# Attention with paired branches: score matmuls issued per step, finalize in place, x loads four deep

### What does this kernel compute?

```python
h = rmsnorm(x, g_pre)                                   # x: (4, 4096, 2048) f32
q_lat, kv_lat, k_pe, gate_mla, dq, dk, dv, gate_diff = split(h @ w_in)
# latent group, 8 heads: q, k (128 + 64 rotary), v from the low-rank latents
o_mla = softmax(causal(q @ k.T * scale)) @ v
# differential group, 8 heads: two maps of head dim 64 over one v of 128
a = softmax(causal(q1 @ k1.T / 8 + alibi)) - lam * softmax(causal(q2 @ k2.T / 8 + alibi))
o_diff = rmsnorm(a @ dv, g_diff_sub) * (1 - lam_init)
mixed = concat(o_mla * silu(gate_mla), o_diff * silu(gate_diff))
out = x + rmsnorm(mixed @ w_out, g_post)
```

### What was edited?

In `attention`, the loop goes over steps, not units: the exponentials of both branches of step i, the score matmuls of both branches of step i+1, then the value and sum matmuls of both branches of step i. The look-ahead of a differential head is one step instead of three units; each branch has two score banks and three `PT` tiles of its own. `fin_diff` reads the accumulators in PSUM directly, and the norm's sum matmul, logarithm and exponential follow at once, in the tile's own place in the program. The gate and bias tiles of the differential heads get two buffers each. In `stage0`, x has four buffers instead of two; the new two lie on the second weight buffer `wg1`, so the load of the second weight group waits until `stage0` has read them.

```diff
         def stage0(goff):
+            for b_ in (Bxt[2], Bxt[3]):
+                b_.w = Bwg[1].w
+                b_.r = dict(Bwg[1].r)
             for tb in range(NBo):
-                i = cnt["blk"] % 2
-                cnt["blk"] += 1
+                i = tb % 4
+                i2 = tb % 2
...
-            units = [(idx, br) for idx in range(len(flat)) for br in range(nbr)]
-            def emit_qk(u):
-                idx, br = units[u]
+            def emit_qk(idx):
                 j, t, (kb, c0, mk) = flat[idx]
-                bank = take_bank()
-                bank_of[u] = bank
-                sch.op("pe", lambda e: qk_fn(e, br, ps[bank], kb, j, c0), ...)
+                for br in range(nbr):
+                    bank = ST[br][idx % len(ST[br])]
+                    sch.op("pe", lambda e, ...: qk_fn(e, br, ps[bank], kb, j, c0), ...)
...
-            for u in range(min(la, NU)):
-                emit_qk(u)
-            for u in range(NU):
-                emit_exp(u)
-                if u + la < NU:
-                    emit_qk(u + la)
-                emit_pv(u)
-                while pending and pending[0][0] <= u:
-                    fin_b(pending.pop(0)[1], bank_of[u])
+            for idx in range(min(la, n)):
+                emit_qk(idx)
+            for idx in range(n):
+                emit_exp(idx)
+                if idx + la < n:
+                    emit_qk(idx + la)
+                emit_pv(idx)              # on a tile's last step: fin_fn(j)
...
-                      [0, 1, 2], ..., PTm, BPTm, fin_mla, None, ..., 2)
+                      [[0, 1, 2]], ..., PTm, BPTm, fin_mla, ..., 2)
...
-            def fin_a(j, h=h, s=s):     # copies of ps[4..7], 2 reciprocals, 3 combines, Square
-            def fin_b(j, bank, h=h, s=s):  # sum matmul into a score bank, Ln, Exp, 2 multiplies
+            def fin_diff(j, h=h, s=s):
+                sch.op("dve", ... reciprocal(out=rL1[:], in_=ps[6][:]) ...)
+                sch.op("dve", ... reciprocal(out=rL2[:], in_=ps[7][:]) ...)
+                sch.op("dve", ... tensor_tensor(out=t1[:], in0=ps[4][:], in1=rL1[:], op=ALU.mult) ...)
+                sch.op("dve", ... tensor_tensor(out=t2[:], in0=ps[5][:], in1=rL2[:], op=ALU.mult) ...)
+                sch.op("dve", ... scalar_tensor_tensor(out=od[:], in0=t2[:], scalar=negl[:, 0:1], in1=t1[:], ...) ...)
+                sch.op("act", ... activation(out=sqd[:], in_=od[:], func=AF.Square) ...)
+                sch.op("pe", ... matmul(ps[6][:], lhsT=onesb[:], rhs=sqd[:], start=True, stop=True) ...)
+                sch.op("act", ... activation(out=lnd[:], in_=ps[6][:], func=AF.Ln, ...) ...)
+                sch.op("act", ... activation(out=rsd[:], in_=lnd[:], func=AF.Exp, scale=-0.5) ...)
+                sch.op("dve", ... scalar_tensor_tensor(out=ud[:], in0=od[:], scalar=gsub8[:, 0:1], in1=rsd[:], ...) ...)
+                sch.op("dve", ... tensor_tensor(out=mixT[:, 8 + h, tc], in0=ud[:], in1=gtd[s][:, tc], op=ALU.mult) ...)
...
-                      [0, 1, 2, 3], ..., PTd, BPTd, fin_a, fin_b, ..., 3, reads_exp=[Bbt[s]], defer=8)
+                      [[0, 1], [2, 3]], ..., PTd, BPTd, fin_diff, ..., 1, reads_exp=[Bbt[s]])
```

More of the change, by code:

```diff
@@ L291, in build_program @@
         xt = [s1.alloc([128, D], F32, f"xt{i}") for i in range(2)]
-        Bxt = [Buf("xt0"), Buf("xt1")]
+        wg1_off = LAT_END + 16 * Sh * 2 + 16 * 512 * 2
+        xt2, _ = ar.at(wg1_off, [128, D], F32, "xt2")
+        xt3, _ = ar.at(wg1_off + D * 4, [128, D], F32, "xt3")
+        xt += [xt2, xt3]
+        Bxt = [Buf("xt0"), Buf("xt1"), Buf("xt2"), Buf("xt3")]
         xb = [s1.alloc([128, D], BF16, f"xb{i}") for i in range(2)]
@@ L355, in stage0, with tr @@
                 sch.op("act", lambda e, i=i: e.activation(out=rsc[:, i:i + 1], in_=lnc[:, i:i + 1], func=AF.Exp, scale=-0.5), reads=[Bc], writes=[Bc])
-                sch.op("dve", lambda e, i=i: e.scalar_tensor_tensor(out=xb[i][:], in0=xt[i][:], scalar=rsc[:, i:i + 1], in1=gpre_bc[:], op0=ALU.mult, op1=ALU.mult), reads=[Bxt[i], Bc], writes=[Bxb[i]])
+                sch.op("dve", lambda e, i=i, i2=i2: e.scalar_tensor_tensor(out=xb[i2][:], in0=xt[i][:], scalar=rsc[:, i:i + 1], in1=gpre_bc[:], op0=ALU.mult, op1=ALU.mult), reads=[Bxt[i], Bc], writes=[Bxb[i2]])
                 for hb in range(2):
-                    bank = 4 + 2 * i + hb
+                    bank = 4 + 2 * i2 + hb
                     pv = ps[bank][:].bitcast(BF16).rearrange("p (c t) -> p c t", c=8)
-                    def tr(e, i=i, hb=hb, pv=pv):
+                    def tr(e, i2=i2, hb=hb, pv=pv):
                         for c in range(8):
-                            inst = e.transpose(pv[:, c, :], xb[i][:, (hb * 8 + c) * 128:(hb * 8 + c + 1) * 128], identb[:])
+                            inst = e.transpose(pv[:, c, :], xb[i2][:, (hb * 8 + c) * 128:(hb * 8 + c + 1) * 128], identb[:])
                         return inst
-                    sch.op("pe", tr, reads=[Bxb[i], Bc], writes=[psB[bank]])
+                    sch.op("pe", tr, reads=[Bxb[i2], Bc], writes=[psB[bank]])
                     dst = hT[:, hb * 8:hb * 8 + 8, tb * 128:(tb + 1) * 128]
@@ L370, in stage0 @@
                         sch.op("dve", lambda e, dst=dst, pv=pv: e.tensor_copy(out=dst, in_=pv[:, :, :]), reads=[psB[bank]], writes=[BhT[tb // 4]])
+            for b_ in (Bxt[2], Bxt[3]):
+                toks = list(b_.r.items()) + ([b_.w] if b_.w is not None else [])
+                for k_, v_ in toks:
+                    if Bwg[1].r.get(k_, 0) < v_:
+                        Bwg[1].r[k_] = v_
         def load_group(slot, pieces):
@@ L491, in build_program @@
             groups = stage1_groups(goff, own)
+            gslot[0] = 0
             slots = []
@@ L529, in col_groups, with attention @@
             return res
-        def attention(nbr, qk_fn, v_fn, exp_args_fn, gw, STpool, Obank_fn, Lbank_fn, PT, BPT, fin_a, fin_b, reads_qk, reads_v, la, reads_exp=(), defer=6):
+        def attention(nbr, qk_fn, v_fn, exp_args_fn, gw, ST, Obank_fn, Lbank_fn, PT, BPT, fin_fn, reads_qk, reads_v, la, reads_exp=()):
             flat = [(j, t, stp) for j, st in enumerate(steps_by_tile) for t, stp in enumerate(st)]
-            units = [(idx, br) for idx in range(len(flat)) for br in range(nbr)]
[L534 to L542, removed]
-            def emit_qk(u):
-                idx, br = units[u]
-                j, t, (kb, c0, mk) = flat[idx]
-                bank = take_bank()
-                bank_of[u] = bank
-                sch.op("pe", lambda e: qk_fn(e, br, ps[bank], kb, j, c0), reads=reads_qk, writes=[psB[bank]])
-            def emit_exp(u):
-                idx, br = units[u]
-                j, t, (kb, c0, mk) = flat[idx]
[L554 to L567, removed]
@@ new lines, in attention, with emit_exp @@
+            n = len(flat)
+            def emit_qk(idx):
+                j, t, (kb, c0, mk) = flat[idx]
+                for br in range(nbr):
+                    bank = ST[br][idx % len(ST[br])]
+                    sch.op("pe", lambda e, br=br, bank=bank, kb=kb, j=j, c0=c0: qk_fn(e, br, ps[bank], kb, j, c0), reads=reads_qk, writes=[psB[bank]])
+            def emit_exp(idx):
+                j, t, (kb, c0, mk) = flat[idx]
+                for br in range(nbr):
+                    bank = ST[br][idx % len(ST[br])]
+                    pi = idx % len(PT[br])
+                    for (b0, b1) in col_groups(c0, gw):
+                        cs = slice(b0 * 128, b1 * 128)
+                        kw = exp_args_fn(kb, (4 * j + b0) // gw)
+                        sch.op("act", lambda e, bank=bank, br=br, pi=pi, cs=cs, kw=kw: e.activation(out=PT[br][pi][:, cs], in_=ps[bank][:, cs], func=AF.Exp, **kw),
+                               reads=[psB[bank], Bc] + list(reads_exp), writes=[BPT[br][pi]])
+                    if mk is not None:
+                        cs = slice(c0 * 128, (c0 + 1) * 128)
+                        sch.op("dve", lambda e, br=br, pi=pi, cs=cs, mk=mk: e.tensor_tensor(out=PT[br][pi][:, cs], in0=PT[br][pi][:, cs], in1=masksb[:, mk, :], op=ALU.mult),
+                               reads=[Bc], writes=[BPT[br][pi]])
@@ L568, in emit_pv @@
+            def emit_pv(idx):
                 j, t, (kb, c0, mk) = flat[idx]
@@ L571, in emit_pv, with f @@
                 cs = slice(c0 * 128, 512)
[L572 to L583, removed]
-            for u in range(min(la, NU)):
-                emit_qk(u)
-            for u in range(NU):
-                emit_exp(u)
-                if u + la < NU:
-                    emit_qk(u + la)
-                emit_pv(u)
-                while pending and pending[0][0] <= u:
-                    fin_b(pending.pop(0)[1], bank_of[u])
-            while pending:
-                fin_b(pending.pop(0)[1], bank_of[NU - 1])
+                for br in range(nbr):
+                    pi = idx % len(PT[br])
+                    ob = Obank_fn(br, j)
+                    lbk = Lbank_fn(br, j)
```

(65 more changed lines are left out.)

### What did one profiled run look like?

How to read it: one execution, slowest core, us unless ns; L and a number is a source line. 1 busy time by engine, 2 the same in 40 slices (tenths; PEclk the granted TensorE clock), 3 DMA queues, 4 the chain that set the end, 5 groups by cost and what they waited for, 6 DMA issues and landing times.

```text
span 4610.3 us, 46614 instructions; the slowest of 8 cores (4585.0 to 4610.3 us)
## 1 busy us (share of the span) xinstructions
PE 3597.9 (78%) x13376; PEld 1204.9 (26%) x13376; DVE 1176.8 (26%) x1748; ACT 1746.2 (38%) x3560; POOL 181.1 (4%) x291
## 2 busy tenths in 40 slices
PE   0399438999997989986686777877787786877898
PEld 0244223444443444442111111111111111111144
DVE  3311331011003444353212212122212213122133
ACT  2310141100104455544676674544444443443322
POOL 0011000111110000000000000000000000000000
PEclk9999659999998999998555555555555555555599
DMA  4323341433421010003301001010100101000044
GB/s 89 111 41 73 79 123 19 94 84 75 110 59 21 23 17 14 14 19 73 56 1 32 0 1 32 0 32 1 32 0 0 32 0 32 1 10 0 8 139 156
DMA packets 128877, 196.30 MB, mean 43 GB/s; under 512 B 61184, under 2 KB 106368, under 8 KB 117120
## 3 DMA queue, kind: packets, MB, share of 16 engines
q0 software_dynamic: 80048, 84.10, 10.0%
q1 hardware_dynamic: 48592, 109.22, 7.4%
HBM read 185.10 MB, written 54.53 MB: 52 GB/s over the span
## 4 chain that ended last, share of the span: by engine, by line
PE 68%; DVE 14%; ACT 11%; issue 5%; DMA 2%; ACTq 0%; DVEq 0%; POOL 0%; SPq 0%; POOLq 0%
PE psb L379 21%; PE psb L577 14%; PE psb L578 11%; PE psb L768 10%; ACT PTd L559 6%; PE psb L826 5%; PE psb L695 3%; PE psb L696 3%; DVE fC L777 2%; DVE fD L778 2%; DVE xb L356 2%; ACT junk L353 1%; PE psb L363 1%; DVE rL L702 1%; DMA t_posi<-posrow 1%
## 5 line engine op out<-in xcount | busy, mean ns | idle before, releaser
L559 ACT ACTIVATE PTd<-psb,bt 128x128 bf16<-128x128 f32 (+3 forms) x2176 | 984.7, 473 | 636.2 <-PE psb L768 499.0
L577 PE MATMUL psb<-PTd,Vd 128*128 128x512 bf16 (+3 forms) x1280 | 680.5, 532 | 395.6 <-ACT PTd L559 342.0
L379 PE MATMUL psb<-hT,wg 128*128 128x512 bf16 (+1 forms) x3328 | 736.7, 385 | 31.9 <-DVE ckvT L412 21.3
L768 PE MATMUL psb<-Q,K 64*128 64x512 bf16 (+3 forms) x1280 | 676.3, 534 | 54.8 <-DMA Vd<-dvs_scr 32.0
L578 PE MATMUL psb<-PTd,onesb 128*128 128x512 bf16 (+3 forms) x1280 | 715.6, 560 | 0.0
L379 PEld LDWEIGHTS psb<-hT,wg 128*128 128x128 bf16 (+1 forms) x3328 | 331.0, 100 | 436.9 <-issue 61.1
L559 ACT ACTIVATE PTm<-psb 128x512 bf16<-128x512 f32 (+3 forms) x640 | 337.6, 533 | 258.1 <-PE psb L696 233.5
L563 DVE TENSOR_TENSOR PTd<-PTd,masksb 128x128 bf16<-128x128 bf16 x512 | 115.0, 225 | 1225.0 <-ACT PTd L559 1224.2
L768 PEld LDWEIGHTS psb<-Q,K 64*128 64x128 bf16 x1280 | 127.6, 101 | 947.3 <-issue 946.1
L577 PEld LDWEIGHTS psb<-PTd,Vd 128*128 128x128 bf16 x1280 | 133.6, 104 | 868.3 <-issue 851.6
L363 PE MATMUL psb<-identb,xb 128*128 128x128 bf16 x512 | 59.7, 309 | 319.9 <-DVE xb L356 319.9
(11 more groups left out here) (120 smaller groups left out, 2300.1 us busy)
## 6 DMA issues: line engine op xcount, KB each, us to landing
xt<-xp SPq DMA_DIRECT2D x32, 1024.0 KB, 5.7
wg<-w_in POOLq DMA_DIRECT2D x15, 2048.0 KB, 17.9
gate_scr<-stf POOLq DMA_DIRECT2D x64, 256.0 KB, 2.7
xo<-xp SPq DMA_DIRECT2D x16, 1024.0 KB, 8.4
out<-yo SPq DMA_DIRECT2D x16, 1024.0 KB, 5.9
dkT_scr<-stg POOLq DMA_DIRECT2D x64, 128.0 KB, 2.1
dvs_scr<-stg POOLq DMA_DIRECT2D x64, 128.0 KB, 2.0
gtm<-gate_scr SPq DMA_DIRECT2D x8, 1024.0 KB, 4.9
```

The source lines that it names most:

```text
L379: inst = e.matmul(ps[bank][0:M, 0:N], lhsT=lhs_fn(k), rhs=rhs_fn(k), start=(k == 0), stop=(k == 15))
L559: sch.op("act", lambda e, cs=cs, kw=kw: e.activation(out=PT[pi][:, cs], in_=ps[bank][:, cs], func=AF.Exp, **kw), reads=[psB[bank], Bc] + l ...
L577: e.matmul(ps[ob][:, cs], lhsT=v_fn(br, kb), rhs=PT[pi][:, cs], start=first, stop=last, skip_group_check=True)
L768: return e.matmul(pst[:, os_], lhsT=K12[s][pr, ks], rhs=Q12[s][pr, qs], start=True, stop=True)
```

### How long did it take before?

| | us |
|---|---|
| two timed runs, median | 4754.17 (4623.78 and 4884.56) |
| profiled execution, its own time | 4611.88 |
| its span on the slowest core | 4610.3 |
| TensorE busy | 3597.9 (78%) |
| ScalarE busy | 1746.2 (38%) |
| VectorE busy | 1176.8 (26%) |
| one reciprocal of the finalize, 128x512 | 3.35 |

### What was expected?

It took low-clock TensorE to bound the differential heads from head 3 on, ScalarE the two before. Pairing saves about 235 us (4390 us), near 470 us with the clock up, finalize and prefetch little or nothing: 4160 us, range 4060 to 4420.

### Faster or slower?

The edit saved 13.7% of the run time.

The change made the kernel faster: 3986.97 us (median of all executions), a ratio to the kernel before of 0.8634 with a 95% interval of 0.8607 to 0.8661. The range forecast was 4060 to 4420 us, so the direction was right and the gain larger than forecast. Executions in which one die ran at a lower clock are left out of every ratio, and where a single execution is given for a run, it is one without this. Timed again beside the experiments, the kernel before took 4605.39 us (median).

What follows compares the result with a forecast made beforehand.

Steps and rivals of the forecast that it cites:

- a pair costs what one matmul costs: Differential heads: both branches' score matmuls, side by side on different row halves, take near 0.43 us, about one matmul's time.
- a change between half and full array costs time, and two of four go away: Each differential step: two instead of four changes between half and full array, some 0.24 us in a 2.4 us step.
- the denser stream lifts the clock: TensorE in the differential heads: the denser stream should let the clock rise from 0.50; held the likeliest case.
- pairing at the low clock only: Heads 3 to 7, diagonal steps and head 2: steps of about 2.4 against 3.01 us save about 235 us: 4390 us.
- pairing and clock are worth 470 us: Differential heads at the 2.4 GHz level: saving near 470 us, with some 5 us lost after each finalize.
- the step at the high clock: Differential heads at the 2.4 GHz level: ScalarE bounds a step at about 1.45 us.
- the finalize gives little: End of each tile: copies go, but sum matmul, logarithm and exponential enter every tile's path; about 13 us stay.
- heads 0 and 1 gain nothing from pairing, and x prefetch nothing: Two heads: ScalarE full at 0.41 us per exponential; x prefetch gives nothing, as each block's chain hardly waits for a load.

### Why was the prediction right on the pairing and the clock, and wrong on the finalize?

**The main cause.** With scores, value and sum matmuls in turn, TensorE stayed at its 1.2 GHz level through the differential heads; with the two score matmuls of a step side by side it rose to 2.4 GHz for most of each tile. The pairing alone, put into the kernel before, took it from 4605.39 to 4075.71 us with the granted clock in heads 3 to 6 going from 0.53 to 0.79. Taking the pairing alone out of the kernel after gave 4530.05 us and a clock of 0.52. So of the 618 us between 4605.39 and 3986.97 us the pairing makes 530 to 543 us, by way of the clock above all: a full step took 3.01 us before, takes 2.36 us paired at the low clock and 1.29 us at the high one.

**That a pair costs what one matmul costs: right.** Two score matmuls on different halves of the array took 0.61 us together. With both put on the same half they took 1.03 us, and the kernel took about 80 us more than the kernel after (4069.31 us). A step at the low clock took 2.36 us; the forecast was about 2.4 us.

**That a change between half and full array costs time, and two of four go away: right.** Before, a unit of three 512-column matmuls took 1.51 us, and with zero-padded scores over the whole array, without any such change, 1.27 us. The difference is 0.12 us for each of its two changes. The other steps at the low clock bear this out: with 0.42 us a matmul (a third of 1.27 us) and two changes, five matmuls in turn would take 2.36 us and six 2.78 us; measured were 2.36 us for a paired step and 2.79 us with both scores on the same half. The Trainium skill says in "TensorEngine Tiling (Array Packing)", section Key Properties, that a change of tiling mode drains TensorE, without a figure. The traces here agree.

**That the denser stream lifts the clock: right in the outcome, and it is most of the gain; the reason stays open.** With pairing at the low clock only, the forecast was 235 us; the pairing alone gave 530 us. The lift doesn't hang on the pair running at the same time. It came when both scores sat on the same half, one after the other, and it came in the old order of units with zero-padded scores (4040.91 us). The two kernels whose clock stayed low, the one before and the one after with the scores apart, have four changes in a step; those whose clock rose have two or none. Whether the changes themselves hold the clock down is not shown: the steps with fewer changes are also shorter (at the low clock 2.36 us paired, 2.54 us padded and 2.79 us on the same half, against 3.01 us before), and in diagonal steps, with four changes as well, the kernel before did reach 0.98 (3711 to 3714 us) for a short time. Gapless it already was, as a window of the kernel before shows (same columns as the windows above):

```profile
3500.00:3540.00 40.00, 40.00 (x81) 6.22 (x80) 0.00 (x0) 18.50 (x27) 0.00 (x0) 0.50 0.00 1
```

TensorE is shown busy for 40.00 of 40 us, and the clock stays at 0.50. The time of the changes, 0.24 us of each unit of 1.51 us, counts as busy there. The Trainium skill, in "TensorE: Matmul & The Clock Gate", Part 1, has the clock follow how busy the array has been. By the busy column of this profile alone that rule would have lifted the clock here, and it did not; here the measurement decides.

**That pairing and clock are worth 470 us: some 60 us short.** The pairing alone gave 530 us. The mis-sized term is first the step at the high clock: 1.45 us was forecast for it and 1.29 us measured, because ScalarE's exponentials follow each other every 0.64 us where half of 1.45 us, 0.72 us, was assumed. Four in a row took 2.40 us, 0.60 us each, already in the kernel before (a row below shows it). Over 240 full steps that is at most 38 us, since some of them still run at the low clock. With the pairing alone heads 3 to 6 gained 363 us (1061 less 698) and head 2 69 us (274 to 205); the forecast gave no shares, so the other 20 us can't be laid to one term.

**That the finalize gives little: wrong; this step failed most.** The forecast put the new finalize at about nothing: the copies go, the norm moves into every tile's path, and the wait of some 13 us from the last value matmul of a tile to the first of the next stays. That wait indeed stayed: 13.7 us with the old finalize and the new order (3239.86 to 3253.58), 13.3 us with the new one. What it left out is the second part of the old finalize, eight units later. Its logarithm and exponential stand in ScalarE's program ahead of the next exponentials and wait for a sum matmul that stands behind the value matmuls. With the pairing alone they held up the exponentials of heads 3 to 6 for another 2.5 to 3.0 us in three of a head's four tiles. The kernel after has both inside the one wait, in the place of the four copies, which waited for one another for 3 us:

```profile
3144.71 3.36 DVE L764 RECIPROCAL rL<-psb 128x512 f32<-128x512 f32 x1 [0.44 <-PE psb L581]
...
3155.06 0.58 PE L772 MATMUL psb<-sqd,onesb 128*128 128x512 bf16 x1 [10.26 <-ACT sqd L769]
...
3155.79 0.69 ACT L774 ACTIVATE lnd<-psb,epsc 128x512 f32<-128x512 f32 x1 [1.09 <-PE psb L772]
3156.57 0.63 ACT L775 ACTIVATE lnd<-lnd 128x512 f32<-128x512 f32 x1
3157.11 2.41 ACT L562 ACTIVATE PTd<-psb,bt 128x512 bf16<-128x512 f32 x4
...
3158.14 0.58 PE L580 MATMUL psb<-PTd,Vd 128*128 128x512 bf16 x1 [1.95 <-DVE rL L776]
```

The logarithm and exponential run in ScalarE's idle time, and the exponentials that follow are not stopped again. The hold could be read from the kernel before, at the low clock: there the exponentials stopped for 6.5 us (3079.63 to 3086.12), and TensorE stood idle twice, for 0.93 and 0.72 us:

```profile
3078.94 0.69 ACT L559 ACTIVATE PTd<-psb,bt 128x512 bf16<-128x512 f32 x1 [0.82 <-PE psb L768]
...
3084.80 0.69 ACT L789 ACTIVATE fD<-psb,epsc 128x512 f32<-128x512 f32 x1 [5.17 <-PE psb L788]
...
3085.63 0.58 PE L768 MATMUL psb<-Q,K 64*128 64x512 bf16 x1 [0.93 <-ACT fD L789]
3086.12 2.40 ACT L559 ACTIVATE PTd<-psb,bt 128x512 bf16<-128x512 f32 x4
...
3086.93 0.58 PE L577 MATMUL psb<-PTd,Vd 128*128 128x512 bf16 x1 [0.72 <-ACT PTd L559]
```

All of the change but the pairing is worth 89 us beside the paired order (4075.71 less 3986.97) and 75 us beside the order of before (4605.39 less 4530.05). That it is the finalize is read from the traces, not run by itself: in heads 3 to 6 the three holds (8 us), the shorter waits in a head (1 us) and the shorter wait at its end (18.5 to 16.1 us, where the copies are gone too) make some 11.5 of the 12 us that a head lost without it. The doubled bias tile shows no gain: at the change of heads the first exponentials wait 2.28 us for the bias rows with the single tile (first row, the pairing alone) as with two (the kernel after):

```profile
3140.80 2.42 ACT L559 ACTIVATE PTd<-psb,bt 128x512 bf16<-128x512 f32 x4 [2.28 <-DVE bt L765]
3098.80 2.42 ACT L562 ACTIVATE PTd<-psb,bt 128x512 bf16<-128x512 f32 x4 [2.28 <-DVE bt L753]
```

One part of the change even costs time. The gate tile now belongs to the same load as keys, queries and values, and the first score matmuls of head 0 wait for it: they come 37.1 us after the bias operation that opens the heads (2141.4 us), where it was 26.7 us before (2148.6 us). These 10 us hide what the finalize gives in head 0. Before and after:

```profile
2175.32 1.04 PE L768 MATMUL psb<-Q,K 64*128 64x512 bf16 x4 [32.04 <-DMA Vd<-dvs_scr]
2178.48 1.04 PE L760 MATMUL psb<-Q,K 64*128 64x512 bf16 x4 [42.33 <-DMA gtd<-gate_scr]
```

**That heads 0 and 1 gain nothing from pairing, and x prefetch nothing: right.** With the pairing alone head 0 took 321 us and head 1 295 us, against 323 and 296 us before. There every 128 columns need an exponential of 0.41 us. The differential heads open at 2141 us after the change and at 2143 us in the run that kept two x buffers; in the kernel before they open at 2149 us on its slowest core and from 2137 us on the others. (The forecast put these heads at 2190 to 4335 us of the span; in the trace they run from 2149 to 4358 us. No term of the sum hangs on that.)

The three misses add up: some 60 us of pairing and clock, 89 us of finalize with what came along with it, and 19 us because the forecast started from 4624 us where later executions of the kernel before gave 4605 us. Together they are 168 us of the 173 us between 4160 and 3987 us; the rest is the rounding of the forecast.

### What carries over to other kernels?

Where a matmul uses half of the array's rows, set its turns together: two on different halves cost what one does, and each change between half and full array that goes away saves 0.12 us at the low clock. In this kernel the clock rose with it, and that was worth more than the saved matmul time: a full step went from 3.01 us to 2.36 us by the pairing and to 1.29 us with the clock up. Padding with zeros to the full array did no worse when the order was left as it was (4040.91 us in one execution, against 4075.71 us). Price small work that stands in an engine's program order by what waits behind it, and not only by the wait in which it is placed: taking the second part of the finalize and the copies out of the way was worth 75 us at the low clock as well as 89 us at the high one.

### What did the runs show of the hardware?

A TensorE that the profile shows as busy without a gap can stay at the 1.2 GHz level: 40.00 of 40 us busy, clock 0.50. With matmuls of the same size, the scores on one half of the array one after the other, and half as many changes between half and full array, it rose (0.79 over 3000 to 3700 us). What decides it stays open: in diagonal steps with all four changes it reached 0.98 in the kernel before. A matmul over 64 partitions alternating with full ones took longer than the same columns zero-padded to 128 partitions: 1.51 us for a unit against 1.27 us, both at the low clock.
